# Interleaving the first decode pair with the first attention units, and re-ordering page reads, key loads and group norm in a hybrid decoder layer

**Trace summary.** One profiled execution on the slowest core, in us unless ns is written; L12 is line 12 of the kernel. 1 busy time (PEld: TensorE's weight loads), 2 busy tenths in 40 slices (PEclk: granted clock), 3 DMA queues, 4 the chain that ended last, 5 costly groups with the idle time before them and its releaser, 6 DMA issues.

```text
span 1520.3 us, 30420 instructions
## 1 busy us (share of the span) xinstructions
PE 1472.1 (97%) x12426; PEld 1145.5 (75%) x12426; DVE 839.6 (55%) x1671; ACT 406.1 (27%) x830; POOL 189.4 (12%) x256
## 2 busy tenths in 40 slices
PE   9999999999999999998999889999999999999997
PEld 8887578777767766876666767888788888888886
DVE  7654068533343345412777345777666666666664
ACT  3112362122222213213777551111311111001011
POOL 1000334422123113203100311000000000000000
PEclk9999999999999999999999999999999999999999
DMA  6222633211111227644300686332222222222221
GB/s 255 84 84 70 208 127 128 85 45 45 45 44 45 86 68 229 205 141 133 106 1 2 202 307 268 126 102 96 71 84 83 83 83 80 78 81 95 84 97 59
DMA packets 57399, 163.94 MB, mean 108 GB/s; under 512 B 7312, under 2 KB 19696, under 8 KB 55952
## 3 DMA queue, kind: packets, MB, share of 16 engines
q1 hardware_dynamic: 48608, 121.46, 24.2%
q0 software_dynamic: 7936, 39.40, 7.3%
q10 hardware_dynamic: 720, 1.16, 0.2%
HBM read 144.01 MB, written 22.15 MB: 109 GB/s over the span
## 4 chain that ended last, share of the span: by engine, by line
PE 91%; DVE 3%; issue 2%; DMA 1%; ACT 1%; SPq 1%; POOLq 0%; POOL 0%; DVEq 0%; ACTq 0%
PE acc L1019 25%; PE acc L1166 14%; PE acc L1902 5%; PE acc L1874 5%; PE acc L1883 5%; PE acc L1191 3%; PE acc L1927 2%; PE acc L1129 2%; PE acc L1288 2%; PE acc L1633 2%; PE acc L1114 2%; PE acc L1657 2%; PE acc L1646 2%; PE acc L1302 1%; PE acc L1546 1%
## 5 line engine op out<-in xcount | busy, mean ns | idle before, releaser
L1019 PE MATMUL acc<-sb_work,sb_ring 128*128 128x272 f32 x602 | 150.8, 392 | 0.0
L1019 PE MATMUL acc<-sb_work 128*128 128x272 f32 x530 | 133.0, 393 | 0.6 <-DVE sb_work L3046 0.6
L2384 ACT ACTIVATE sb_omemT<-acc 128x272 f32<-128x272 f32 x74 | 29.3, 396 | 386.0 <-PE acc L1874 234.5
L1019 PEld LDWEIGHTS acc<-sb_work,sb_ring 128*128 128x128 f32 x602 | 114.4, 190 | 23.6
L1019 PEld LDWEIGHTS acc<-sb_work 128*128 128x128 f32 x530 | 100.5, 190 | 22.0 <-issue 1.4
L1166 PE MATMUL acc<-sb_work,sb_ring 128*128 128x272 f32 x360 | 100.8, 408 | 0.6 <-DVE sb_work L2587 0.6
L1191 PE MATMUL acc<-sb_work,sb_ring 128*128 128x272 f32 x320 | 77.8, 395 | 2.3 <-ACT sb_work L2081 2.3
L2682 DVE TENSOR_TENSOR sb_work<-acc,sb_cst 128x384 f32<-128x384 f32 (+1 forms) x41 | 22.7, 553 | 101.0 <-PE acc L1288 101.0
L1874 PE MATMUL acc<-sb_work,sb_ring 128*128 128x272 f32 x308 | 77.2, 393 | 1.0 <-issue 1.0
L1883 PE MATMUL acc<-sb_work,sb_ring 128*128 128x272 f32 x308 | 77.1, 392 | 0.0
L1166 PEld LDWEIGHTS acc<-sb_work,sb_ring 128*128 128x128 f32 x360 | 63.6, 189 | 15.1 <-issue 2.1
(11 more groups left out here) (476 smaller groups left out, 2802.3 us busy)
## 6 DMA issues: line engine op xcount, KB each, us to landing
sb_ring<-w_stream SPq DMA_DIRECT2D x144, 512.0 KB, 3.5
sb_work<-pages SPq DMA_DIRECT2D x56, 192.0 KB, 3.9
branch_gates<-sb_work SPq DMA_DIRECT2D x24, 272.0 KB, 4.6
sb_work<-branch_gates POOLq DMA_DIRECT2D x8, 816.0 KB, 14.8
sb_ring<-w_stream SPq DMA_DIRECT2D x16, 384.0 KB, 3.4
sb_work<-mem_kT SPq DMA_DIRECT2D x8, 512.0 KB, 7.9
sb_work<-mem_v SPq DMA_DIRECT2D x8, 512.0 KB, 9.2
query_features<-sb_work SPq DMA_DIRECT2D x10, 272.0 KB, 4.6
```

Of the source, the lines that this page charges most:

```text
L1019: mm = pe.matmul(out, w[:, q, :], x[q], start=q == 0, stop=q == n - 1)
```

**Old kernel.**

- median of 3 runs: 1520.49 us (1520.44 to 1524.29)
- profiled execution: 1521.93 us, span 1520.3 us
- TensorE matmul busy: 1472.1 us (97%)
- VectorE, ScalarE, GpSimd busy: 839.6, 406.1, 189.4 us
- chain that ended last: PE 91%, DVE 3%, issue 2%, DMA 1%, ACT 1%, SPq 1%
- moved by DMA: 163.94 MB, mean 108 GB/s

**Task.**

```python
q, kv, gn, pr, mq, mg = split_cols(hp @ w_in[l], IN_SPLITS)
kc = compress_rows(kc_r, *cmp_k)
o_nsa = nsa_prompt(q, nsa_gates(gn), kc, vc, ks_r, vs_r, kw_r, vw_r)
s_p, y_ = rwkv_scan(...)
o_rwkv = rwkv_out(y_, r_, k_, v_, g_, rwkv_ln_g[l], rwkv_ln_b[l], rwkv_rk[l])
o_mem = mem_attend(mq, mk, mv)
xp = merge_ffn(xp, o_nsa, o_rwkv, o_mem, mg, *out_p)
...
# decode samples: the same, with keys and values gathered from pages
kc = compress_rows(jnp.concatenate([gather_pages(cache_cmp_k[l], page_table), kc_n], axis=1), *cmp_k)
ksb = to_blocks(jnp.concatenate([gather_pages(cache_slc_k[l], page_table), ks_n], axis=1))
kw = jnp.concatenate([cache_win_k[l], kw_n], axis=1)
o_nsa = nsa_attend(qh, t_new, kc, vc, ksb, vsb, kw, vw, t_w_s, gates)
...
def rwkv_out(y, r, k, v, g, ln_g, ln_b, r_k):
    mean = jnp.mean(y, axis=-1, keepdims=True)
    var = jnp.mean(jnp.square(y - mean), axis=-1, keepdims=True)
    yn = (y - mean) * lax.rsqrt(var + GN_EPS)
```

**Modification.** The mean and the variance of two neighbouring head pairs are computed as products of 64 rows by 64 columns, interleaved, instead of products of 128 by 128; the variance lands on the crossed partitions, and ScalarE reads it back in two logarithms. The page keys of the first decode pair are issued in four groups, each behind a store of the fill, with the page numbers read ahead of the first group. The first decode pair's steps stand between the first two units of attention, its compression waits for an earlier event, and a small Gelu precedes it on ScalarE. The first two memory scores stand before the transposes of the last two attention units. The window keys of the third pair and two late window values are loaded before attention, into a spare region. GpSimd reads the page numbers of its later loads before it waits for attention's end, and issues the gates after one wait.

```diff
@@ -355,11 +355,13 @@
         K_BUF, K_TIMES = (0, 0, 1, 0), (1, 2, 1, 3)
-        k_win = [region(smp1 + 6144, 2, WIN), region(T_CK * T + NB * P, 2, WIN)]
+        spare = smp1 + 7168 + 2 * CMP // 2 * P
+        k_win = [region(smp1 + 6144, 2, WIN), region(spare, 2, WIN)]
...
                  + [region(3072 - KT * T + b * WIN, WIN // P, P) for b in range(2)],
-                 [region(smp0 + 4096 + b * WIN, WIN // P, P) for b in range(4)]]
+                 [region(smp0 + 4096 + b * WIN, WIN // P, P) for b in range(2)]
+                 + [region(spare + (2 + b) * WIN, WIN // P, P) for b in range(2)]]
@@ -386,7 +388,8 @@
-        mem_at = [-KT * T + b * D for b in (0, 1, 2, 4, 5)] + [smp1 + b * D for b in (7, 8, 9, 10, 0, 1, 2, 3, 4, 5, 6)]
+        mem_at = [-KT * T + b * D for b in (0, 1, 2, 4, 5)] + [smp1 + b * D for b in (7, 8, 9)] + [smp0 + 5 * D]
+        mem_at += [smp1 + b * D for b in range(7)]
@@ -706,8 +709,8 @@
-            def page_keys(p, b, ids):
-                for n in range(NPG):
+            def page_keys(p, b, ids, first=0, last=NPG):
+                for n in range(first, last):
@@ -717,13 +720,6 @@
             for f in range(N_FILL):
-                if f == N_FILL - 5:
-                    sp.wait_ge(consts_in, 48)
-                    sp.wait_ge(rows_mm, 1)
-                    sp.wait_ge(wkv_stored, 32)
-                    page_keys(0, 0, pages_of(0, 0))
-                    page_keys(0, 1, pages_of(0, 1))
-                    window_keys(0)
@@ -737,6 +733,19 @@
                     sp.dma_start(to, fill_pair[:, f % 2, :]).then_inc(spilled[f % 2], 16)
+                if f == N_FILL - 6:
+                    sp.wait_ge(consts_in, 48)
+                    sp.wait_ge(rows_mm, 1)
+                    sp.wait_ge(wkv_stored, 32)
+                    ids = pages_of(0, 0), pages_of(0, 1)
+                    page_keys(0, 0, ids[0], 0, 5)
+                elif f == N_FILL - 5:
+                    page_keys(0, 0, ids[0], 5)
+                    page_keys(0, 1, ids[1], 0, 2)
+                elif f == N_FILL - 4:
+                    page_keys(0, 1, ids[1], 2)
+                elif f == N_FILL - 3:
+                    window_keys(0)
@@ -748,6 +757,9 @@
             page_keys(2, 0, pages_of(2, 0))
+            window_keys(2)
+            for b in range(2):
+                sp.dma_start(v_win[1][2 + b], A["win_v"][6 + b].rearrange("(k p) c -> p k c", p=P)).then_inc(v_late, 16)
@@ -757,10 +769,8 @@
             page_keys(2, 1, ids)
-            window_keys(2)
...
             def late_values(b):
-                sp.dma_start(v_win[1][2 + b], A["win_v"][6 + b].rearrange("(k p) c -> p k c", p=P)).then_inc(v_late, 16)
@@ -938,29 +948,31 @@
-            def last_keys():
+            def last_keys(ids):
...
                     pool.dma_start(k_pages[K_BUF[3]][:, 1, n].rearrange("p k c -> p (k c)"),
-                                   A["pages"][bass.ds(page(NB - 1, n), 1), :, 0:3, :].rearrange("a p k c -> p (a k c)"))\
+                                   A["pages"][bass.ds(ids[n], 1), :, 0:3, :].rearrange("a p k c -> p (a k c)"))\
...
-            def values(h, first, last):
+            def values(h, first, last, ids=None):
...
                     for n in range(NPG):
+                        at_ = ids[n] if ids else page(4 * h + b, n)
                         pool.dma_start(v_slc[h][:, b, n, :],
-                                       A["pages"][bass.ds(page(4 * h + b, n), 1), :, 3, :].rearrange("a p c -> p (a c)"))\
+                                       A["pages"][bass.ds(at_, 1), :, 3, :].rearrange("a p c -> p (a c)"))\
...
             values(0, 0, 4)
+            ids = [[page(b, n) for n in range(NPG)] for b in (4, NB - 1, 5)]
             pool.wait_ge(ma_done, MA + QT)
-            values(1, 0, 1)
+            values(1, 0, 1, ids[0])
             pool.wait_ge(ss_mm, 4)
-            last_keys()
-            values(1, 1, 2)
+            last_keys(ids[1])
+            values(1, 1, 2, ids[2])
@@ -977,13 +989,9 @@
             pool.dma_start(yT, rwkv_out).then_inc(y_stored, 16)
-            for m in range(1, 4):
+            pool.wait_ge(ms_s, MS + 2)
+            for m in range(1, 7):
                 gates(m)
-            pool.wait_ge(ms_s, MS + 1)
-            for m in range(4, 6):
-                gates(m)
-            pool.wait_ge(ms_s, MS + 2)
-            gates(6)
@@ -1433,19 +1441,37 @@
+            def mean_and_var(m, s):
+                for b in range(2):
+                    toks = slice(b * HALF_T, (b + 1) * HALF_T)
+                    for e in range(2):
+                        ones = const("headsum")[feats[e], feats[e]]
+                        mean = pe.matmul(acc[0][feats[e], b, 0:HALF_T], ones, zT[feats[e], m, toks], start=True, stop=True)
+                        var = pe.matmul(acc[2][feats[1 - e], b, 0:HALF_T], ones, gn_sqr[feats[e], s % 2, toks],
+                                        start=True, stop=True)
+                return mean, var
...
             for i in range(PAIRS):
-                if i < PAIRS - 1:
-                    pe.wait_ge(gn_diff, i + 1)
-                    tokens(0, const("headsum"), zT[:, i + 1, :]).then_inc(gn_mean, 1)
...
                     pe.wait_ge(gn_log, i)
-                tokens(2, const("headsum"), gn_sqr[:, i % 2, :]).then_inc(gn_var, 1)
+                if i < PAIRS - 1:
+                    pe.wait_ge(gn_diff, i + 1)
+                    settle()
+                    mean, var = mean_and_var(i + 1, i)
+                    mean.then_inc(gn_mean, 1)
+                    var.then_inc(gn_var, 1)
+                else:
+                    tokens(2, const("headsum"), gn_sqr[:, i % 2, :]).then_inc(gn_var, 1)
+                if i == 0:
+                    fill(("gn", i))
...
                     new_states(i + 2)
-                fill(("gn", i))
+                if i:
+                    fill(("gn", i))
@@ -1536,7 +1562,7 @@
                 else:
-                    pe.wait_ge(rows_done, 4)
+                    pe.wait_ge(cs_copied, QT)
@@ -1558,13 +1584,16 @@
                 if j:
-                    pe.wait_ge(ss_dve, DVE_OUT[p] + (p == 2))
+                    if p:
+                        pe.wait_ge(ss_dve, DVE_OUT[p] + (p == 2))
+                    else:
+                        pe.wait_ge(cs_o, QT)
...
                         pe.wait_ge(sq_done, 1)
-                        pe.wait_ge(cs_shift, QT)
+                        pe.wait_ge(rows_done, 4)
@@ -1611,6 +1640,18 @@
                   .then_inc(si_mm, 1)
+            def first_pair():
+                compress(0)
+                page_scores(0, 0)
+                window_scores(0)
+                chunk_rows(0)
+                pe.wait_ge(ss_act, 1)
+                att_scores(0)
+                page_scores(0, 1)
+                new_scores(0)
+                pe.wait_ge(ss_dve, 1)
+                att_scores(1)
@@ -1659,13 +1700,7 @@
-            pe.wait_ge(cs_o, QT)
-            pe.wait_ge(rows_done, 4)
-            sample_pair(0)
-            pe.wait_ge(ss_act, 1)
-            pe.wait_ge(sw_done, 1)
-            pe.wait_ge(sb_done, 1)
-            pe.wait_ge(ss_dve, 1)
+            first_pair()
@@ -1677,13 +1712,18 @@
-            for u in range(N_ATT + 3):
+            for u in range(2, N_ATT + 3):
...
                     att_scores(u)
-                if 2 <= u < N_ATT + 2:
+                if u == 2:
+                    pe.wait_ge(sb_done, 1)
+                if u < N_ATT:
                     att_turn(u - 2)
+                if u == 3:
+                    pe.wait_ge(sw_done, 1)
...
                     memory_scores(u - N_ATT)
+                    att_turn(u - 2)
@@ -2203,11 +2243,16 @@
             for i in range(PAIRS):
+                act.wait_ge(gn_var, i + 1)
+                if i < PAIRS - 1:
+                    lower, upper = slice(0, HD), slice(HD, P)
+                    act.activation(h2(gn_inverse[lower, i, :]), acc[2][upper, :, 0:HALF_T], ACT.Ln, bias=stat[upper, 21:22])
+                    act.activation(h2(gn_inverse[upper, i, :]), acc[2][lower, :, 0:HALF_T], ACT.Ln, bias=stat[lower, 21:22])\
+                       .then_inc(gn_log, 1)
+                    gn_square(i + 1)
+                else:
+                    act.activation(h2(gn_inverse[:, i, :]), acc[2][:, :, 0:HALF_T], ACT.Ln, bias=stat[:, 21:22]).then_inc(gn_log, 1)
                 act.activation(bonusT[:, i, :], bonusT[:, i, :], ACT.Identity, bias=v("lnb", i)).then_inc(gn_bonus, 1)
-                if i < PAIRS - 1:
-                    gn_square(i + 1)
-                act.wait_ge(gn_var, i + 1)
-                act.activation(h2(gn_inverse[:, i, :]), acc[2][:, :, 0:HALF_T], ACT.Ln, bias=stat[:, 21:22]).then_inc(gn_log, 1)
@@ -2236,17 +2281,28 @@
                                ACT.Gelu_apprx_tanh, bias=pre_bias).then_inc(sh_done, 1)
-                act.wait_ge(ss_mm, 2 * p + 1)
-                act.activation(scores[r, h, :, S0:S0 + PAST // 2], acc[0][r], ACT.Copy).then_inc(ss_act, 1)
```

(31 more changed lines are left out.)

**Effect.** About level: a run takes 0.46% less time than it did.

| | before | changed |
|---|---|---|
| median of 20 runs | 1522.3 us (1516.69 to 1528.37) | 1515.91 us (1511.88 to 1521.27) |
| ratio | 1 | 0.9954, 95% interval 0.9944 to 0.9964 |
| span of the profiled execution | 1520.3 us | 1515.3 us |
| granted clock of TensorE over the span | 0.996 | 0.992 |

The start itself, 1520.5 us in three runs, is 1522.3 us in twenty.

A forecast was written before the change was run, and what follows sets the result against it. TensorE, busy 97% of the span, was taken to bound the kernel. Terms of 3.5 + 2.3 + 4.5 + 3 + 0.5 - 1.5 = 12.3 us gave 1508 us, range 1503 to 1514.

The forecast's parts named there:

- the group norm: Mean and variance as quarters, four at once, take an estimated 0.92 us per pair instead of 1.83; 3.5 us counted.
- the fill: TensorE's 2.3 us wait for a fill buffer goes once page-key groups are issued behind the stores; 2.3 us saved.
- the first decode pair: Attention's work partly fills holes and keeps more clock; 4.5 of 8.2 us counted, including the 1.0 us wait before first compression.
- the later pairs: Compression waits 2.7 us for pages, 1.5 for window keys; early page numbers and moved loads should save 3 us.
- the moved memory scores: Memory scores moved in the program give perhaps 0.5 us.
- a part given back: At the merge: 1.5 us taken back, because a faster start meets the same weight and gate loads.
- The fear that quarters overlap only 1.6-fold: Group norm, in the strongest way to the other side: quarters overlap too little, so group norm loses 2.3 us.

**Why the prediction came out too low.**

The forecast summed gains from the group norm, the fill, the first decode pair, the later pairs and the moved memory scores, less a part given back, to 12.3 us below a start of 1520.5 us; the changed kernel gained 6.4 us in the medians of twenty runs (1522.3 to 1515.91), a ratio of 0.9954, and 0.9932 when it was compared once more. The first two were right. The main cause of the shortfall is the later pairs: the loads moved for them were to save 3 us and saved nothing, for the last pair's keys landed no sooner after their buffer came free (16.9 us, before the change 15.9), and with all these loads put back the kernel was as fast as far as the times can tell (ratio 0.9935). The first decode pair's stretch fell short too, by 3 us in the changed kernel's traces.

- **Group norm, forecast 3.5 us: right.** The stretch from its first product to the first product behind it fell from 31.87 to 28.39 us in every trace that has the quarters, products of 64 by 64 on a quarter of the array, and is 31.87 us with the group norm alone undone; that kernel took 1517.92 us against 1514.48 us. Four 64 by 64 records begin within 0.03 us, and a pair's mean and variance take 0.97 us instead of 1.83 where they stand closest. The fear that quarters overlap only 1.6-fold was unfounded. It rested on 59 short records taking 1.10 us instead of 1.8 in sequence, and the 1.8 stands in no row; at the pace of the full records, 1.83 us for eight of 272 columns, 59 records of 33 columns come to an estimated 1.64 us. The Trainium skill, "TensorEngine Tiling (Array Packing)", Overview, describes the array as four independent tiles in the 64 by 64 form; by that rule four run at a time, and the trace agrees. At 0.86 us a pair five pairs would save an estimated 4.3 us, and the stretch shrank by 3.5; the changed kernel's trace has one wait for VectorE there, of 0.5 us, and one of 0.2 us for ScalarE, whose second logarithm was the forecast's reason to count less.
- **Fill buffer and the wait before the first compression, forecast 2.3 + 1.0 us: right.** Both waits are gone, and the stretch from the start of the compressed attention to the first compression fell from 66.40 to 62.77 us, by 3.6 us.
- **First decode pair, forecast 3.5 us beside that wait, of which part was the clock: too large.** The step said that attention's work would fill holes and that fewer holes would keep the clock. In both traces of the changed kernel the granted clock still fell to 0.72 for 12 us, as in the trace before, and the stretch from the first compression to pair 1's shrank by only 1.1 us (150.11 to 149.0). With the same dip on both sides, that is what the interleaving and the moved memory scores, forecast 0.5 us, gave together; they were not told apart. In five traces of kernels with the same instructions there the clock stayed at 1.00 and the stretch was 145.5 to 146.2 us, 4.0 to 4.6 us shorter than before; some 3 us of that is the dip that did not come. Whether the interleaving makes the dip rarer is not shown, with one trace of the kernel before. What decides whether it comes is not settled either: the holes are of the same length up to the dip (1.19 to 1.20 and 0.54 to 0.55 us).
- **Later pairs, forecast 3 us saved: wrong, and the main cause.** The step took two waits, 1.5 us before pair 2 and 2.7 us before the last pair, for two separate costs. They are one: the last pair's keys may load only when pair 1 gives up their buffer, and then take 15.9 us before the change (860.0 to 875.9) and 16.9 us after it (849.3 to 866.25), at 345 and 306 GB/s. The loads taken out of that time were few, for 5.49 MB moved in it before and 5.18 MB after. With pair 2's wait removed TensorE is simply at the last pair sooner and waits there, 5.6 us: from the start of pair 1's compression to that of the last pair it takes 27.4 us before, 27.9 and 27.6 us in the changed kernel's two traces. With all these load changes undone, both old waits came back, the same stretch took 27.1 us and the kernel 1514.05 us, ratio 0.9935, the same as with them (0.9932). So the early page numbers and the moved loads bought nothing.
- **What was not foreseen: the time behind the last wait.** From the last compression to the merge it took 43.0 us before and 48.3 and 45.2 us in the changed kernel's two traces. Two parts account for most of that. The last compression took 7.21 us before, and 9.61 and 7.54 us after, with a granted clock over 10 us of 1.00, 0.75 and 1.00. And pauses of TensorE that the profile puts down to "issue", in which it waited for nothing that the profile shows, came to 3.1 us before and 5.5 us in both traces after; without these two parts the stretch is 32.2 to 33.9 us in all eight traces. So from pair 1 to the merge 2.4 to 5.8 us were lost where 3 had been counted as saved. It did not take one long wait: with the loads put back, behind a wait of 2.3 us, the clock was 0.83 and the compression took 8.87 us. With TensorE merely kept busy during the last wait, the clock stayed at 1.00, the compression took 7.21 us and the pauses 2.5 us, and pair 1 to the merge took 70.5 us, what it took before the change (70.4); that is one trace. The Trainium skill, "TensorE: Matmul & The Clock Gate", HAM oscillation, tells that waits for DMA put TensorE's clock down to half. Here a lower clock followed in five of seven waits of 2.3 to 5.6 us, while waits of 2.7 (kernel before) and 3.6 us (second trace of the changed kernel) left it at 1.00.
- **The pauses put down to "issue": cause open.** In the kernel before and in both traces of the changed kernel, each pause of 0.7 us or more ends some 2 to 3 us after a packet of the DMA queue that the profile calls "instruction" (in the first trace of the changed kernel packets from 892.0 and 899.5 us, pauses up to 894.88 and 902.16). That TensorE waits there for its next instructions is likely, and no run tests it.
- **Why the loads could not come sooner.** Sync engine and GpSimd issued together, and a faster issue by GpSimd only put more transfers into the same engines: with its numbers read inline again the last pair's compression started 26.5 us behind pair 1's, not later than the 27.6 to 28.5 us of three kernels that read them early. With 1.25 MB of values held back, and the memory keys behind them, it was 25.6 us. The Trainium skill, "DMA: Bandwidth & Descriptors", Issuing engines are not separate DMA queues, says that transfers of all issuers interleave on the same 16 engines and that more issuers save only issue time; the trace agrees, with a DMA share of 1.02 in the changed kernel's stretch before the last pair.
- **A faster merge start meeting its loads, forecast 1.5 us lost: not seen.** From merge to end it took 601.37 us before and 600.75 after.

In the first trace of the changed kernel the parts add up to the difference of the two spans, 5.0 us: 2.0 before the group norm began, 3.5 in it, 3.6 up to the first compression, 1.1 up to pair 1's, 0.5 lost up to the last pair's, 5.3 lost from there to the merge, 0.6 gained after it. Luck brought the total nearer to the forecast: the 2.0 us at the start arose in a part whose program the change leaves as it was, and the 1.5 us held back for the merge were not lost.

What stays open, beside the dips and the pauses: where those 2.0 us come from, and the 0.2% between two comparisons of the same two programs.

**What to carry to other kernels.**

A wait for a load that starts when a buffer comes free is one budget: count from the release to the landing, and see how much work lies in between, before a wait ahead of it is removed. Here the bytes between release and landing hardly changed, 5.49 and 5.18 MB, so two waits became one longer wait before the last pair, and nothing was saved. Small products whose rows and columns are independent paid well as quarters, 0.97 us instead of 1.83, where four of them, on different quarters of the array, stood side by side in the program.

**What the runs showed of the hardware.**

The granted clock behind an idle time was not fixed by its length: 0.72 and 1.00 came behind the same instructions with the same holes, and a wait of 3.6 us kept 1.00 where one of 2.3 us was followed by 0.83. A dip behind the first pair cost about 3 us; the one behind the last wait of the changed kernel's first trace cost 2.4 us in the next compression alone. Products whose results nobody reads, 5.6 us of them in a wait of about 6 us, went with a clock of 1.00 in the one trace that has them.
